# Three transformer blocks on one core: the norms sum squares with the tokens on the partitions

## The chip, the core and the metric

The kernel runs on one core of a Trainium2 chip (trn2), as one program. TensorE (PE in the profile, PEld for its weight loads), VectorE (DVE), ScalarE (ACT), GpSimd (POOL) and SyncE (SP) each work through an instruction queue of their own and wait for one another by semaphores. The metric is the device time of one execution, in microseconds, as the median of several runs.

## The reference

The reference is a chain of three blocks over 512 tokens of width 1024. The first holds two gated feed-forward layers and a mixer, with three layer norms (and a fourth over the 512 channels of its convolution); the second a mixer with a delta rule and a layer that picks experts; the third a retention and a state-space mixer and a feed-forward layer. What the change touches is the norms:

```python
def layer_norm(x, g, b):
    xf = x.astype(jnp.float32)
    mu = jnp.mean(xf, axis=-1, keepdims=True)
    var = jnp.mean(jnp.square(xf - mu), axis=-1, keepdims=True)
    y = (xf - mu) * lax.rsqrt(var + LN_EPS) * g.astype(jnp.float32) + b.astype(jnp.float32)
    return y.astype(x.dtype)

def rms_norm(x, w):
    xf = x.astype(jnp.float32)
    y = xf * lax.rsqrt(jnp.mean(xf * xf, axis=-1, keepdims=True) + EPS)
    return (y * w.astype(jnp.float32)).astype(x.dtype)
```

## The kernel before

Activations lie transposed: `x` is a tile of 128 partitions (features of a block) by 8 blocks by 512 tokens. A norm over the features is therefore a sum across partitions. The class `Norm` does it with TensorE: a product with `p.ones`, a 128x128 matrix of ones, puts the sum over the partitions into every partition of a PSUM bank, and eight blocks (four in two of the norms) accumulate there.

A norm runs in these steps. With `center`, TensorE sums the blocks of x (line 147), VectorE subtracts the mean block by block (line 189). ScalarE squares each block into a ring of four slots, or two, of `sq` (line 166); TensorE adds each squared block to the second sum as it comes (line 153), and its semaphore `sq_used` gives the slot back. Behind the last block ScalarE takes the root of the mean with eps added, 128x512 (line 170), VectorE its reciprocal in place, 128x512 (line 193), and then scales block after block by gain and reciprocal (line 200). ScalarE adds the bias (line 175) and rounds the result to the high part of a pair (line 179), VectorE subtracts for the low part (`rest`, line 71). The table that ScalarE needs for the root is loaded where another function was used before.

There are twelve such norms. Nine of them stand in front of a large product: `linear` multiplies a weight matrix, block by block from a ring that SP fills, with the activations. Each weight unit is split by VectorE into a high and a low part (`split_block`, lines 332 and 71), and each product is formed from three products of these parts. The stages that `linear` gets in `stages` are its `front`: on every engine they run ahead of the product's loop, and the first output block waits for the low parts of the last stage as they come. On VectorE the first two weight units are split before the front's stages (lines 351 to 356). In two places several norms follow one another in one front: two in front of "gm" (a layer norm, then an RMS norm that takes its result through `after`), three in front of "gates" (the 16 meta tokens, the second block's last norm, then an RMS norm of its result). Three norms stand by themselves, through `norm` and `run`: the one over the convolution's channels, the one over four blocks of `uv`, and the kernel's last.

Line 572 is not part of a norm and not changed: in the first mixer it forms 48 columns of the modulation, each a product of a 128x128 chunk of `acc`, loaded as weights, with one column of ones. Its shape is used below.

`clear_semaphores` (line 39) clears the semaphores used so far and puts a barrier of all engines; it is called between large parts.

Of the kernel before, what the change touches and what calls it, by code (L numbers as in the profile page):

```python
# [13 lines left out]
P = 128  # L14
# [63 lines left out]
class Split:  # L78
# [15 lines left out]
    def vector(self, dve):  # L94
        for k in range(self.kb):
            dve.wait_ge(self.hi_ready, k + 1)
            self.parts.rest(self.p.nc, (slice(None), k, slice(None)), self.src[:, k, :]).then_inc(self.lo_ready, 1)


class Norm:  # L100
# [7 lines left out]
    def __init__(self, p, ctx, src, dst, kb, width, eps, gain, bias=None, center=True, func=ACT.Identity,  # L108
                 parts=None, first=0, after=None, squares=None, rstd=None):
# [3 lines left out]
        halves = 1 if width <= 512 else 2  # L113
        self.spans = [(j * (width // halves), width // halves) for j in range(halves)]
# [5 lines left out]
        self.sums = p.ps(ctx, "sums", [P, 2 if center else 1, halves, 512])  # L120
        self.mean_ready, self.centered, self.sq_ready, self.sq_used, self.eps_set, self.rms_ready, self.rstd_ready, \
            self.scaled, self.done, self.hi_ready, self.lo_ready = p.sems(
                ctx, "mean_ready", "centered", "sq_ready", "sq_used", "eps_set", "rms_ready", "rstd_ready",
                "scaled", "done", "hi_ready", "lo_ready")
# [3 lines left out]

    def halved(self, ap):
        return ap if len(self.spans) == 1 else ap.rearrange("p (a t) -> p a t", a=2)  # L130

    def total(self, s):
        n = self.spans[0][1]
        return self.sums[:, s, 0, 0:n] if len(self.spans) == 1 else self.sums[:, s, :, 0:n]
# [6 lines left out]
    def tensor(self, pe):  # L141
        nc, kb = self.p.nc, self.kb
        if self.center:
            for k in range(kb):
                self.source_ready(pe, k)
                for j, (c, n) in enumerate(self.spans):
                    last = nc.tensor.matmul(self.sums[:, 0, j, 0:n], self.p.ones, self.src[:, k, c:c + n],
                                            start=(k == 0), stop=(k == kb - 1))
            last.then_inc(self.mean_ready, 1)
        for k in range(kb):  # L150
            pe.wait_ge(self.sq_ready, k + 1)
            for j, (c, n) in enumerate(self.spans):
                last = nc.tensor.matmul(self.sums[:, 1 if self.center else 0, j, 0:n], self.p.ones,  # L153
                                        self.sq[:, k % self.slots, c:c + n], start=(k == 0), stop=(k == kb - 1))
            last.then_inc(self.sq_used, 1)

    def scalar(self, act):
        nc, kb, center = self.p.nc, self.kb, self.center
        for k in range(kb):
# [22 lines left out]
    def vector(self, dve):  # L182
        nc, kb = self.p.nc, self.kb
        lag = 3 if self.dst is not None else min(2, self.slots - 1)
        nc.vector.memset(self.eps_col[:], self.eps).then_inc(self.eps_set, 1)
        if self.center:
            dve.wait_ge(self.mean_ready, 1)
            for k in range(kb):
                nc.vector.scalar_tensor_tensor(out=self.halved(self.dst[:, k, :]), in0=self.total(0), scalar=-1.0 / (kb * P),
                                               in1=self.halved(self.src[:, k, :]), op0=ALU.mult, op1=ALU.add) \  # L190
# [18 lines left out]
def run(p, stages):  # L209

    with ExitStack() as ctx:
# [13 lines left out]
        def _(dve):  # L225
            for stage in stages:
                stage.vector(dve)


def linear(p, name, w, kb, nb, x, act_out=None, dve_out=None, width=T, x_from=0, slots=RING,  # L230
# [15 lines left out]
    with ExitStack() as ctx:  # L246
# [80 lines left out]
        def _(dve):  # L327
# [23 lines left out]
            split_block(0, 0)  # L351
            if front:
                if m == 1:
                    split_block(0, 1)
                for stage in front:
                    stage.vector(dve)
# [135 lines left out]
def first_block(p, x, mod):  # L492

    nc, d = p.nc, p.dram
    with ExitStack() as ctx:
# [22 lines left out]
        with ExitStack() as c:  # L518
            mix = p.sb(c, "mix", [P, DB, T])
            with ExitStack() as c2:  # L520
# [3 lines left out]
                with ExitStack() as c3:  # L524
                    x_parts = Parts(p, c3, "x", [P, DB, T])
                    in_projection_and_modulation(p, x_parts, proj, c_cols, acc,
                                                 lambda c4: layer_norm(c4, ln1_g, ln1_b, x_parts, squares=proj[:, 0:4, :],
                                                                       rstd=proj[:, 4, :]))
# [578 lines left out]
def mixer2(p, x, mix, ln3, gain, shift, gm_norm, o_norm):  # L1107
# [3 lines left out]
    with ExitStack() as ctx:  # L1111
# [3 lines left out]
        with ExitStack() as c:  # L1115
# [12 lines left out]
            with ExitStack() as c2:  # L1128
# [9 lines left out]
                with ExitStack() as c3:  # L1138
# [834 lines left out]
def third_block(p, x):  # L1973
# [3 lines left out]
    with ExitStack() as ctx:  # L1977
# [5 lines left out]
        with ExitStack() as c:  # L1983
            mix = p.sb(c, "mix", [P, 16, T])
            with ExitStack() as c2:
                hn = Parts(p, c2, "hn", [P, DB, L3])

                def normed_tokens(c3):
# [3 lines left out]
                    return [Norm(p, c3, meta, None, DB, META, RMS_EPS, norm1, center=False, parts=hn), done,  # L1992
                            Norm(p, c3, x, None, DB, T, RMS_EPS, norm1, center=False, parts=hn, first=META, after=done)]
# [776 lines left out]
```

## Time and profile before

| | |
|---|---|
| median of 3 runs | 4787.92 us (4786.52 to 4788.14) |
| the profiled execution | 4793.84 us |
| its span, first to last instruction | 4792.0 us |
| mean granted TensorE clock in it | 0.927 of 2.4 GHz |
| TensorE busy | 4120.4 us (86%) |
| VectorE busy | 2539.7 us (53%) |
| ScalarE busy | 1050.7 us (22%) |

Durations come from the one profiled execution, which is 5.9 us longer than the median of the runs. A share of busy time is a mean over stages that have different limits; during a norm TensorE, ScalarE and VectorE work in turn on one tile. The granted clock is a share of 2.4 GHz: 1.00 is that, 0.50 is 1.2 GHz, and a value between is a mean over a stretch that had both. In a timeline a row merges equal instructions that follow one another, with the start, the time from the first's start to the last's end, and in brackets how long the engine had been idle and what ended that.

### The profile page before, as it was taken

The page shows a single profiled execution, that of the slowest core. Times are in us where ns is not written, and L with a number is a line of the kernel's source. Part 1 is how long each engine was busy: PE and PEld are TensorE (multiplying, and loading weights), DVE is VectorE, ACT ScalarE, POOL GpSimd, SP SyncE. Part 2 cuts the span into 40 slices and gives each one's busy share as a digit, 9 for nine tenths or more (in the row PEclk, how much of TensorE's full clock was granted, in tenths as well). Part 3 has the DMA queues.
Part 4 walks back from the last instruction along what each step waited for, and adds up shares of the span by engine and source line. Part 5 has one row for each costly group of instructions (what it writes and reads, how often), then busy time and mean ns, then how long its engine had stood idle before and what let it go on. Part 6 is the DMA issues. An engine that isn't in the chain of part 4 may idle for free. (4 is left out here: it accounts for less than half of the span.)

```text
span 4792.0 us, 51077 instructions
## 1 busy us (share of the span) xinstructions
PE 4120.4 (86%) x19078; PEld 3324.3 (69%) x19078; DVE 2539.7 (53%) x4398; ACT 1050.7 (22%) x1538; POOL 70.7 (1%) x21
## 2 busy tenths in 40 slices
PE   7998976899767376999999989999988876769998
PEld 6876754687555274778888868888866764756876
DVE  4545695444445645388888424444444436664433
ACT  1101131210212021123333322222222102331300
POOL 0000030000000110000000000000000000000000
PEclk9999888999989588999999999999998888889999
DMA  3223500222110002244445545555531211012222
GB/s 135 96 77 128 202 0 36 103 92 76 45 69 18 5 1 79 71 139 158 161 165 182 183 157 188 198 198 191 186 137 45 75 55 45 27 36 70 92 97 74
DMA packets 168757, 490.30 MB, mean 102 GB/s; under 512 B 16752, under 2 KB 50544, under 8 KB 165880
## 3 DMA queue, kind: packets, MB, share of 16 engines
q1 hardware_dynamic: 168584, 488.01, 29.8%
q8 instruction: 106, 1.74, 0.1%
q14 instruction: 67, 0.55, 0.0%
HBM read 418.74 MB, written 69.21 MB: 102 GB/s over the span
## 5 line engine op out<-in xcount | busy, mean ns | idle before, releaser
L332 DVE CAST w_hi<-w_ring 128x1024 fp32r<-128x1024 f32 (+1 forms) x336 | 238.6, 710 | 645.5 <-PE banks L297 495.8
L71 DVE TENSOR_TENSOR w_lo<-w_ring,w_hi 128x1024 fp32r<-128x1024 f32 (+1 forms) x336 | 424.5, 1264 | 11.5
L1700 PE MATMUL up_ps<-h_hi,u_hi 128*128 128x512 f32 x1024 | 407.1, 398 | 23.9 <-DVE u_lo L71 23.9
L1925 PE MATMUL out_ps<-w_hi,v_hi 128*128 128x512 f32 x1024 | 399.7, 390 | 19.2 <-DVE w_lo L71 19.2
L1700 PE MATMUL up_ps<-h_lo,u_hi 128*128 128x512 f32 x1024 | 401.5, 392 | 0.0
L1700 PE MATMUL up_ps<-h_hi,u_lo 128*128 128x512 f32 x1024 | 401.0, 392 | 0.0
L1925 PE MATMUL out_ps<-w_lo,v_hi 128*128 128x512 f32 x1024 | 399.5, 390 | 0.0
L1925 PE MATMUL out_ps<-w_hi,v_lo 128*128 128x512 f32 x1024 | 399.3, 390 | 0.0
L297 PE MATMUL banks<-x_hi,w_hi 128*128 128x512 f32 x896 | 356.5, 398 | 48.4 <-DVE x_lo L71 47.1
L71 DVE TENSOR_TENSOR v_lo<-v_ring,v_hi 128x1024 fp32r<-128x1024 f32 x128 | 156.9, 1226 | 383.3 <-ACT v_hi L1935 383.3
L297 PE MATMUL banks<-x_lo,w_hi 128*128 128x512 f32 x896 | 354.5, 396 | 0.0
L297 PE MATMUL banks<-x_hi,w_lo 128*128 128x512 f32 x896 | 354.2, 395 | 0.0
L71 DVE TENSOR_TENSOR u_lo<-u_ring,u_hi 128x1024 fp32r<-128x1024 f32 x128 | 156.3, 1224 | 240.1 <-ACT u_hi L1715 239.7
L297 PE MATMUL banks<-h_hi,w_hi 128*128 128x512 f32 x576 | 235.5, 409 | 51.5 <-DVE w_lo L71 26.9
L297 PE MATMUL banks<-hn_hi,w_hi 128*128 128x264 f32 (+1 forms) x704 | 186.3, 324 | 84.9 <-DVE w_lo L71 77.4
L1715 ACT ACTIVATE u_hi<-u_ring 128x1024 fp32r<-128x1024 f32 x128 | 135.5, 1059 | 556.5 <-PE up_ps L1700 549.2
L297 PE MATMUL banks<-hidden_hi,w_hi 128*128 128x512 f32 x608 | 239.1, 393 | 20.0 <-DVE w_lo L71 20.0
L1935 ACT ACTIVATE v_hi<-v_ring 128x1024 fp32r<-128x1024 f32 x128 | 135.7, 1060 | 505.5 <-PE out_ps L1925 490.1
L1700 PEld LDWEIGHTS up_ps<-h_hi,u_hi 128*128 128x128 f32 x1024 | 194.3, 190 | 66.0 <-DVE u_lo L71 27.4
L297 PE MATMUL banks<-hidden_lo,w_hi 128*128 128x512 f32 x608 | 238.4, 392 | 0.0
L297 PE MATMUL banks<-hidden_hi,w_lo 128*128 128x512 f32 x608 | 238.3, 392 | 0.0
L297 PEld LDWEIGHTS banks<-x_hi,w_hi 128*128 128x128 f32 x896 | 169.6, 189 | 94.5 <-DVE w_lo L71 30.1
(475 smaller groups left out, 7617.1 us busy)
## 6 DMA issues: line engine op xcount, KB each, us to landing
u_ring<-peer_u SPq DMA_DIRECT2D x128, 512.0 KB, 4.0
v_ring<-peer_v SPq DMA_DIRECT2D x128, 512.0 KB, 3.8
w_ring<-w_in SPq DMA_DIRECT2D x104, 512.0 KB, 3.6
w_ring<-ffn_up SPq DMA_DIRECT2D x88, 512.0 KB, 3.5
peer_acts<-act_ring SPq DMA_DIRECT2D x128, 256.0 KB, 4.3
peer_gates<-staging SPq DMA_DIRECT2D x16, 2048.0 KB, 9.1
gate_ring<-peer_gates SPq DMA_DIRECT2D x16, 2048.0 KB, 11.9
act_ring<-peer_acts SPq DMA_DIRECT2D x128, 256.0 KB, 4.0
```

The source lines that it names most:

```text
L71: return nc.vector.tensor_tensor(self.lo[at], value, self.hi[at].bitcast(F32), ALU.subtract)
L297: last = nc.tensor.matmul(banks[:, j, s, 0:n], a[:, u % 2, k, :], b[:, g * kg + k, x_from + c:x_from + c + n], start=(g == 0 and k == 0 an ...
L332: nc.vector.tensor_copy(w_parts.hi[:, u % 2], ring[:, u % slots]).then_inc(hi_ready, 1)
L1700: last = nc.tensor.matmul(up_ps[:, n % 3, :], a[:, n % 2, k, :], b[:, k, :], start=(k == 0 and part_ == 0), stop=(k == DB - 1 and part_ == 2))
L1715: nc.scalar.activation(w.hi[:, n % 2], ring[:, n % RING3], ACT.Copy).then_inc(hi_ready, 1)
L1925: last = nc.tensor.matmul(out_ps[:, b, :], a[:, n % 2, b * P:b * P + P], r[:, n % 2, :], start=(n == 0 and part == 0), stop=(n == NKEYS - ...
L1935: nc.scalar.activation(v.hi[:, n % 2, :], ring[:, n % RING3, :], ACT.Copy).then_inc(v_hi_ready, 1)
```

## The change

The squares are now the stationary operand. Each squared block is cut into chunks of 128 tokens, each chunk is loaded as weights and multiplied by one column of ones, so that the sums come out with the tokens on the partitions: four columns of 128. The root and the reciprocal are of these four columns. VectorE multiplies the identity matrix by each of the four columns into `spread`, 128x512, and one product of ones with `spread` puts the reciprocals back into every partition, in PSUM, where the scaling reads them.

A root of one column, `warm`, stands at the head of ScalarE's part of a norm, behind a wait for the eps column. VectorE's part takes a function `between`, called behind the centring and ahead of the wait for the root; `linear` hands its first weight splits to the last stage of the front there. In front of "gates" the three norms share one PSUM tile. One more clearing of semaphores stands ahead of the delta rule.

```diff
@@ class Split
+    def vector(self, dve, between):
         for k in range(self.kb):
             dve.wait_ge(self.hi_ready, k + 1)
             self.parts.rest(self.p.nc, (slice(None), k, slice(None)), self.src[:, k, :]).then_inc(self.lo_ready, 1)
+        between()
@@ class Norm: __init__
+        self.chunks = [(t, min(P, width - t)) for t in range(0, width, P)]
-        self.rstd = p.sb(ctx, "rstd", [P, width])[:] if rstd is None else rstd
+        self.warm = p.sb(ctx, "warm", [P, 1])
+        self.root = p.sb(ctx, "root", [P, NC])
+        self.spread = p.sb(ctx, "spread", [P, width])
+        self.sums = p.ps(ctx, "sums", [P, 2, 512]) if sums is None else sums
@@ tensor
         for k in range(kb):
             pe.wait_ge(self.sq_ready, k + 1)
-            for j, (c, n) in enumerate(self.spans):
-                last = nc.tensor.matmul(self.sums[:, 1 if self.center else 0, j, 0:n], self.p.ones,
-                                        self.sq[:, k % self.slots, c:c + n], start=(k == 0), stop=(k == kb - 1))
+            for c, (t, n) in enumerate(self.chunks):
+                last = nc.tensor.matmul(self.sums[0:n, 1, c:c + 1], self.sq[:, k % self.slots, t:t + n], self.p.ones[:, 0:1],
+                                        start=(k == 0 and c == 0), stop=(k == kb - 1 and c == len(self.chunks) - 1),
+                                        skip_group_check=True)
             last.then_inc(self.sq_used, 1)
+        n = self.chunks[0][1]
+        pe.wait_ge(self.spread_ready, 1)
+        nc.tensor.matmul(self.sums[:, 0, 0:width], self.p.ones[0:n, :], self.spread[0:n, :], start=True, stop=True) \
+            .then_inc(self.rstd_ready, 1)
@@ scalar
+        act.wait_ge(self.eps_set, 1)
+        nc.scalar.activation(self.warm[:], self.eps_col[:], ACT.Sqrt)
         for k in range(kb):
...
-        act.wait_ge(self.eps_set, 1)
         act.wait_ge(self.sq_used, kb)
-        nc.scalar.activation(self.halved(self.rstd), self.total(1 if center else 0), ACT.Sqrt, bias=self.eps_col[:],
+        nc.scalar.activation(self.root[0:n, 0:chunks], self.sums[0:n, 1, 0:chunks], ACT.Sqrt, bias=self.eps_col[0:n, :],
                              scale=1.0 / (kb * P)).then_inc(self.rms_ready, 1)
@@ vector
+        between()
         dve.wait_ge(self.rms_ready, 1)
-        nc.vector.reciprocal(self.rstd, self.rstd).then_inc(self.rstd_ready, 1)
+        root = self.root[0:n, 0:chunks]
+        nc.vector.reciprocal(root, root).then_inc(self.root_ready, 1)
+        dve.wait_ge(self.root_ready, 1)
+        nc.vector.tensor_tensor(self.spread[0:n, :].rearrange("p (c t) -> p c t", t=n),
+                                over(self.p.ident[0:n, 0:n].unsqueeze(1), [n, chunks, n]),
+                                over(root.unsqueeze(2), [n, chunks, n]), ALU.mult).then_inc(self.spread_ready, 1)
         dve.wait_ge(self.rstd_ready, 1)
...
                 nc.vector.scalar_tensor_tensor(out=self.out(k), in0=x[:, k, :], scalar=self.gain[:, k:k + 1],
-                                               in1=self.rstd, op0=ALU.mult, op1=ALU.mult).then_inc(self.scaled, 1)
+                                               in1=self.sums[:, 0, 0:self.width], op0=ALU.mult, op1=ALU.mult) \
+                    .then_inc(self.scaled, 1)
@@ linear: vector
-            split_block(0, 0)
-            if front:
-                if m == 1:
+            def first_weights():
+                split_block(0, 0)
+                if front and m == 1:
                     split_block(0, 1)
+            if not front:
+                first_weights()
+            else:
                 for stage in front:
-                    stage.vector(dve)
+                    stage.vector(dve, first_weights if stage is front[-1] else lambda: None)
@@ mixer2
+        p.clear_semaphores()
         delta_rule(p, qkv, ab, z, mix[:, 4:8, :], o_norm)
```

## Rows read from the trace of the kernel before

**Rows 1.** The page, busy time of each engine, with its share and its instructions.

```profile
PE 4120.4 (86%) x19078; PEld 3324.3 (69%) x19078; DVE 2539.7 (53%) x4398; ACT 1050.7 (22%) x1538; POOL 70.7 (1%) x21
```

**Rows 2.** The chain that ended last, the kernel's last norm: start, length, what.

```profile
4768.12 7.15 PE sums L153 x16
...
4775.36 0.70 ACT rstd L170
...
4776.08 3.36 DVE rstd L193
...
4779.47 5.39 DVE x L200 x8
```

**Rows 3.** Lines 170, 193 and 153: shortest, middle and longest instruction in ns.

```profile
L170 ACT ACTIVATE rstd<-sums,eps_col x11: 274/687/687, 781.4 to 4775.4; 128x512 f32<-128x512 f32 x10, 128x16 f32<-128x16 f32 x1
L170 ACT ACT_TABLE_LOAD  x5: 1283/1283/1283, 419.2 to 3591.2; - x5
...
L193 DVE RECIPROCAL rstd<-rstd x11: 253/3353/3354, 782.1 to 4776.1; 128x512 f32<-128x512 f32 x10, 128x16 f32<-128x16 f32 x1
...
L153 PE MATMUL sums<-squares,consts x144: 374/592/1223, 777.6 to 4774.7; 128*128 128x512 f32 x128, 128*128 128x16 f32 x16
```

**Rows 4.** The timeline of TensorE: the products of squares of seven norms.

```profile
411.96 7.13 PE L153 MATMUL sums<-proj,consts 128*128 128x512 f32 x16 [1.45 <-ACT proj L166]
...
777.56 3.70 PE L153 MATMUL sums<-squares,consts 128*128 128x512 f32 x8 [1.45 <-ACT squares L166]
...
860.78 9.81 PE L153 MATMUL sums<-room,consts 128*128 128x512 f32 x16 [6.74 <-ACT room L166]
...
1291.82 9.34 PE L153 MATMUL sums<-squares,consts 128*128 128x512 f32 x16 [12.20 <-ACT squares L166]
...
1363.91 5.70 PE L153 MATMUL sums<-squares,consts 128*128 128x512 f32 x8 [6.50 <-ACT squares L166]
...
1878.36 9.61 PE L153 MATMUL sums<-squares,consts 128*128 128x512 f32 x16 [8.96 <-ACT squares L166]
...
4383.85 7.53 PE L153 MATMUL sums<-squares,consts 128*128 128x512 f32 x16 [3.14 <-ACT squares L166]
```

**Rows 5.** The timeline at line 572; stretches with busy us (count) by engine, then granted clock.

```profile
579.03 20.61 PE L572 MATMUL sums<-consts,acc 128*128 128x1 f32 x96 [10.56 <-PEq L429]
...
579.00:599.60 20.60, 20.57 (x96) 20.55 (x96) 9.82 (x8) 10.17 (x8) 0.00 (x0) 0.50 0.00 1
...
1610.00:1630.00 20.00, 20.00 (x24) 7.33 (x22) 7.60 (x11) 0.00 (x0) 0.00 (x0) 0.50 0.00 1
```

**Rows 6.** Groups by line and shape, TensorE: products of 128 columns in a high-clock stretch.

```profile
L1544 PE MATMUL s_ps<-keys,qT 128*128 128x128 f32 x128 | 14.5, 276 | 1.0 <-PEq L246 1.0
```

**Rows 7.** Stretches behind the products of squares in which TensorE rests.

```profile
1301.20:1308.80 7.60, 0.00 (x0) 0.00 (x0) 6.79 (x7) 3.28 (x6) 0.00 (x0) 0.85 0.00 0
...
3605.10:3615.50 10.40, 0.00 (x0) 0.00 (x0) 8.80 (x10) 1.33 (x3) 0.00 (x0) 0.60 0.00 0
```

**Rows 8.** The timeline from 845 us: the sums of x and the centring.

```profile
845.24 8.80 PE L147 MATMUL sums<-x,consts 128*128 128x512 f32 x16 [2.25 <-PEq L42]
...
859.38 0.69 DVE L189 SCALAR_TENSOR_TENSOR x<-sums,x 128x512 f32<-128x512 f32 x1
...
859.98 4.27 DVE L189 SCALAR_TENSOR_TENSOR x<-sums,x 128x512 f32<-128x512 f32 x7
```

**Rows 9.** Groups by line and shape, VectorE: a difference of 128x512.

```profile
L71 DVE TENSOR_TENSOR x_lo<-x,x_hi 128x512 fp32r<-128x512 f32 x24 | 15.9, 686 | 2.7 <-ACT x_hi L179 2.7
```

**Rows 10.** The timeline of ScalarE from 1368 us: the table and the root.

```profile
1369.69 1.28 ACT L170 ACT_TABLE_LOAD   x1 [4.28 <-PE sums L153]
1370.98 0.69 ACT L170 ACTIVATE rstd<-sums,eps_col 128x512 f32<-128x512 f32 x1
```

**Rows 11.** The timeline of VectorE and SP from 1868 us, around a clearing of semaphores.

```profile
1869.44 0.75 DVE L383 SCALAR_TENSOR_TENSOR x<-banks,mod,x 128x512 f32<-128x512 f32 x1 [4.69 <-PE banks L297]
...
1871.89 0.33 SPq L436 DMA_DIRECT2D keys<-peer_keys  x1
```

More of the change, by code:

```diff
@@ L97, in vector @@
             self.parts.rest(self.p.nc, (slice(None), k, slice(None)), self.src[:, k, :]).then_inc(self.lo_ready, 1)
+        between()
 class Norm:
     def __init__(self, p, ctx, src, dst, kb, width, eps, gain, bias=None, center=True, func=ACT.Identity,
-                 parts=None, first=0, after=None, squares=None, rstd=None):
+                 parts=None, first=0, after=None, squares=None, sums=None):
         self.p, self.src, self.kb, self.width, self.eps = p, src, kb, width, eps
@@ L141, in tensor @@
     def tensor(self, pe):
-        nc, kb = self.p.nc, self.kb
+        nc, kb, width = self.p.nc, self.kb, self.width
         if self.center:
@@ L145, in tensor @@
                 self.source_ready(pe, k)
-                for j, (c, n) in enumerate(self.spans):
-                    last = nc.tensor.matmul(self.sums[:, 0, j, 0:n], self.p.ones, self.src[:, k, c:c + n],
-                                            start=(k == 0), stop=(k == kb - 1))
+                last = nc.tensor.matmul(self.sums[:, 0, 0:width], self.p.ones, self.src[:, k, :],
+                                        start=(k == 0), stop=(k == kb - 1))
             last.then_inc(self.mean_ready, 1)
@@ L180, in scalar, with vector @@
                     .then_inc(self.hi_ready, 1)
-    def vector(self, dve):
+    def vector(self, dve, between):
         nc, kb = self.p.nc, self.kb
+        n, chunks = self.chunks[0][1], len(self.chunks)
         lag = 3 if self.dst is not None else min(2, self.slots - 1)
@@ L188, in vector @@
             for k in range(kb):
-                nc.vector.scalar_tensor_tensor(out=self.halved(self.dst[:, k, :]), in0=self.total(0), scalar=-1.0 / (kb * P),
-                                               in1=self.halved(self.src[:, k, :]), op0=ALU.mult, op1=ALU.add) \
+                nc.vector.scalar_tensor_tensor(out=self.dst[:, k, :], in0=self.sums[:, 0, 0:self.width],
+                                               scalar=-1.0 / (kb * P), in1=self.src[:, k, :], op0=ALU.mult, op1=ALU.add) \
                     .then_inc(self.centered, 1)
+        between()
         dve.wait_ge(self.rms_ready, 1)
-        nc.vector.reciprocal(self.rstd, self.rstd).then_inc(self.rstd_ready, 1)
+        root = self.root[0:n, 0:chunks]
[4 more added lines that the diff above has]
+                                over(root.unsqueeze(2), [n, chunks, n]), ALU.mult).then_inc(self.spread_ready, 1)
         dve.wait_ge(self.rstd_ready, 1)
@@ L526, in first_block @@
                     in_projection_and_modulation(p, x_parts, proj, c_cols, acc,
-                                                 lambda c4: layer_norm(c4, ln1_g, ln1_b, x_parts, squares=proj[:, 0:4, :],
-                                                                       rstd=proj[:, 4, :]))
+                                                 lambda c4: layer_norm(c4, ln1_g, ln1_b, x_parts, squares=proj[:, 0:4, :]))
                 hgrn_and_conv(p, proj, mix, hg, cb, lb0, lb1, acc, c_cols[:, DB:], mod)
@@ L1991, in normed_tokens @@
                     done = Norm(p, c3, x, x, DB, T, RMS_EPS, final2, center=False)
-                    return [Norm(p, c3, meta, None, DB, META, RMS_EPS, norm1, center=False, parts=hn), done,
-                            Norm(p, c3, x, None, DB, T, RMS_EPS, norm1, center=False, parts=hn, first=META, after=done)]
+                    return [Norm(p, c3, meta, None, DB, META, RMS_EPS, norm1, center=False, parts=hn, sums=done.sums), done,
+                            Norm(p, c3, x, None, DB, T, RMS_EPS, norm1, center=False, parts=hn, first=META, after=done,
+                                 sums=done.sums)]
                 linear(p, "gates", d["w_in3"][24:40], DB, 16, hn, act_out=copy_out(p, mix, ACT.Silu), x_from=META,
```

21 lines of the change are left out of this document (6 added, 15 removed).

## The prediction, made before the changed kernel was run

> **What bounds the kernel now.** I read the page first: TensorE is busy for 86% of the span [rows 1], almost all of it in the large products, which the change does not touch. So the question is only what happens in the twelve norms, where TensorE, ScalarE and VectorE hand one tile to each other and nothing else runs. The chain that ended last shows one of them whole, the last norm [rows 2]: squares, then 16 products with the matrix of ones (7.15 us), the root (0.70), the reciprocal of 128x512 (3.36), then the eight scalings. From the end of the products to the first scaling it takes 4779.47 - 4775.27 = 4.20 us, and all of it is on the path. The views of the two lines [rows 3] say that this repeats: eleven roots and reciprocals of 512 columns (0.69 and 3.35 us each; one of them is listed under another tile) and one of 16 columns for the meta tokens; in five of them ScalarE loads its table (1.28 us) between the products and the root. The timeline of TensorE [rows 4] gives the products of squares norm by norm. Numbered in order of time, norms 1 to 4 start centred (sums of x ahead of the squares), 5 to 7 and 9 to 12 are not or follow another norm; norm 8 is the meta tokens'. Eight blocks take 7.13 us where the clock is up (norms 1, 4 and 12 alike, 11 with 7.53) and 9.3 to 9.8 where TensorE had stood still before and the first products run at half clock (3, 5, 7, and 9 and 10 with 9.41 and 9.71); the two norms of four blocks (2 and 6) take 3.70 and 5.70.
>
> **The change part by part.** *The products of squares.* Today a block is two passes of 512 columns. After it, the block is cut into four chunks that are loaded as weights, each with one column of ones: 4 chunks x 2 passes = 8 passes of one column. The trace already holds exactly this shape: line 572 multiplies 128x128 chunks of `acc` by one column of ones, 96 passes back to back in 20.61 us, 0.215 us each [rows 5]. And during them the granted clock is 0.50 (1.2 GHz) to the last, though TensorE is busy for 20.57 of 20.60 us. Another busy stretch did the same: 1610 to 1630 us, products of only four rows, 20.00 us busy of 20.00, clock 0.50 [rows 5]. So at low clock eight blocks cost 64 x 0.215 = 13.7 us and four 6.9. That is the main term, and I take it that a stream which does not bring the clock up for 20 us does not hold it up either. How much high clock is left over after the last product of 512 columns I read from gaps in which TensorE rests: 0.60 over 10.4 us is 2.1 us at 2.4 GHz and the rest at 1.2, 0.85 over 7.6 us is 5.3 us; these are the ends of nine gaps after norms, with a mean of 3.4 [rows 7]. I take 3.4 us. A us of high clock does the work of two (a chunk's pass takes 0.113 us there, rival A), so the products take 13.7 less what is left of these 3.4 us when they begin. Norms 1 to 4 begin about 1.45 us behind the sums of x (the idle in the first row of [rows 4]): 2.0 us left, 11.7 us, norm 2 4.9. Norm 12, behind the last dense product, I treat alike; norm 11 begins 3.1 us and a warm-up behind it: nothing left. Norms 5, 6, 7, 9 and 10 begin at low clock today and stay there. Against [rows 2, 4] that adds: norm 1 4.6, 2 1.2, 3 1.9, 4 4.6, 5 4.4, 6 1.2, 7 4.1, 9 4.3, 10 4.0, 11 6.2, 12 4.6: together 41.1 us. The bounds: with 5.3 us left it is about 11 less, with 2.1 about 6 more.
>
> *The chain behind the products.* Four columns instead of 512. From 512 to 16 columns the root falls from 0.687 to 0.274 us and the reciprocal from 3.353 to 0.253 [rows 3]; by that slope four columns cost 0.26 and 0.18. New are the product of `ident` with the four columns, 128x512 on VectorE, which the trace of before has not with two spread operands: I take 0.69, the row of a 128x512 difference from SBUF [rows 9], nothing excludes 0.2 more or less; and the product that spreads the result, two passes of 512 columns. These come at low clock by the argument above: a pass is busy for up to 1.22 us [rows 3] and the second starts 0.85 behind the first (twice the 0.43 of (7.13 - 0.59)/15 in [rows 4]): 2.07 us; at high clock 1.02. With 0.1 to the root and 0.15 for the other hand-offs the chain is 0.1 + 0.26 + 0.18 + 0.69 + 2.07 + 0.15 = 3.45 us against 4.20: 0.75 less in each of eleven norms, -8.3 us. At high clock it would be 2.4, 1.8 less. The scaling then reads PSUM in place of SBUF; I cost that at nothing, as line 189, which reads PSUM too, is no longer than line 200 [rows 2, 8] (4.27 us for seven against 5.39 for eight).
>
> *The table.* A first root of one column loads it ahead of the squares. In norms 1, 3 and 4 ScalarE stands idle while TensorE sums x, so 1.28 us goes off the path in each; in norm 6, whose block begins with the squares, it goes off behind the products and comes back ahead of the squares. -1.28 x 4 = -5.1, and +1.28 again for norm 6. Norm 8 keeps its load on the path. The warm-up itself, with its wait for the memset, I take at 0.3 us, the 0.274 of the 16-column root [rows 3], in norms 5, 6, 7 and 9 to 12, where the squares queue behind it: 2.1. Together +3.4. The Trainium skill (ScalarE: Activation LUTs, What ACT_TABLE_LOAD costs) puts a drain of about 1380 ns on top of the load. Here the load starts 0.08 us behind the products and the root 0.01 behind the load [rows 4, 10], so no such drain is seen; with it, as an estimate by that page, the sum would be 3 x 1.38 = 4 us lower.
>
> *Norm 8.* Its chunks are 16 columns, so its 3.6 us of products become bound by ScalarE's squares, and a small spread comes in: about -0.7 us, and between -1.5 and +0.5.
>
> *The order on VectorE.* In norm 3 the sums of x end at 845.24 + 8.80 = 854.04, but VectorE splits the first weights ahead of centring, which starts only at 859.38 [rows 8]. Splitting behind the centring lets it start at 854.1: -5.3 us. The splits then lie beside the products of squares, which last to 867. In norms 1 and 4 the splits ended before the sums; nothing is gained or lost, since they still end ahead of the root. What is queued behind the moved splits is the reciprocal, and SP's next weight loads wait for them; the ring already holds the first units, so I cost it at nothing. Where two norms stand in front, the splits go into the second.
>
> *The clearing of semaphores* ahead of the delta rule is a barrier more. The longest hand-over with such a call is 1871.89 - 1870.19 = 1.7 us [rows 11] with a block's own change in it; I take 0.6 and bound it by 0 and 1.7.
>
> *Sum:* 41.1 - 8.3 - 5.1 + 3.4 - 0.7 - 5.3 + 0.6 = +25.7 us. The profiled execution took 4793.8 us around its span of 4792.0, 5.9 more than the median of the runs, 4787.9; the added time is 0.5% of either. On the median: 4787.9 + 25.7 = 4814. From the bounds (the left-over clock, the spread's operands, the clearing) the forecast's own range is 4799 to 4823.
>
> **The rivals.** *A: the stream of chunks keeps the clock up as dense products do.* Then a pass costs what 128 passes of 128 columns do at high clock, 14.5/128 = 0.113 us [rows 6], eight blocks 7.2, as today, and the first term is nothing; the chain is 1.8 us shorter eleven times: 0 - 20.4 - 5.1 + 3.4 - 0.7 - 5.3 + 0.6 = -27.5, 4760 us. For it: TensorE is busy without a gap. Against it: [rows 5], twice. The Trainium skill (TensorE: Matmul & The Clock Gate, Why this matters for your kernels) advises to keep TensorE busy continuously to get past the low clock; taken at its word that is this rival, and the trace does not agree: 20.6 us without a gap at 0.50. Chance 0.05.
>
> *B: the stream doesn't raise the clock, but doesn't let it fall either.* Norms 1 to 4, 11 and 12 then keep 7.2 us (norm 3 gains 2.7) and the short chain; 5, 6, 7, 9 and 10 pay 18.0. 18.0 - 2.7 - 6 x 1.85 - 5 x 0.75 - 5.1 + 3.4 - 0.7 - 5.3 + 0.6 = -6.7: 4781 us. It decides by the clock in the last norm's products: 1.00 or 0.5. For it: no row shows a fall under such a stream that began at high clock. Against it: the same products fail to raise it. Chance 0.09.
>
> *C: the warm-up is in vain*, another table being loaded between it and the root. The loads come back: +5.1, 4819. Against it: norm 5 squares and roots behind norm 4's root with no load, five loads in twelve norms [rows 3]. Chance 0.02.
>
> **How the numbers follow.** Forecast 0.84, A 0.05, B 0.09, C 0.02. About 0.2% (9.6 us) is what can be told from no change. Faster, below 4778: A and a fifth of B: 0.07. Within: the rest of B and a twentieth of the forecast: 0.10. Slower, above 4797.5: 0.83. The range from 4797 to 4823 leaves out A, B and a few hundredths at either end of the forecast.
>
> **What would show it.** In the profile after: the products of line 153's successor at 0.5 of the clock, 11 to 14 us for eight blocks and 0.215 us a pass; 3.4 to 3.5 us from their end to the first scaling; no table load between; norm 3's centring some 5 us sooner behind its sums. Eight blocks in 7 us at 1.00 would make the forecast wrong by 20 to 50 us. A spread product at high clock would take 1 us off each norm; a VectorE product well above 0.7 us would add as much.

## The result, and the profile after

The changed kernel takes 4813.41 us (median of 5 runs, 4808.60 to 4815.27) against 4788.14 (5 runs, 4786.52 to 4789.63): a ratio of 1.0051, 95% interval 1.0037 to 1.0066. The forecast was 4814 in a range from 4797 to 4823, and slower with a chance of 0.83. The profiled execution took 4813.4 us around a span of 4811.6.

The page's row of busy time, against [rows 1]: TensorE is 63 us longer busy, VectorE 27 us less.

```profile
PE 4183.3 (87%) x19582; PEld 3420.3 (71%) x19582; DVE 2512.9 (52%) x4410; ACT 1047.2 (22%) x1550; POOL 70.6 (1%) x21
```

The chain that ended last, again the last norm (start, length, what), against [rows 2]:

```profile
4784.18 11.06 PE sums L147 x64
...
4795.27 0.27 ACT root L171
...
4795.56 0.19 DVE root L197
...
4795.77 0.70 DVE spread L199
...
4796.52 2.09 PE sums L153 x2
...
4798.63 5.36 DVE x L208 x8
```

The products of squares (line 147 now) take 11.06 us in place of 7.15, and from their end at 4795.24 to the first scaling it is 3.39 us in place of 4.20. The timeline of TensorE for norms 1, 2, 3, 6 and 7, against [rows 4]:

```profile
407.88 10.67 PE L147 MATMUL sums<-consts,proj 128*128 128x1 f32 x64 [1.45 <-ACT proj L168]
773.26 3.99 PE L147 MATMUL sums<-consts,squares 128*128 128x1 f32 x32 [1.44 <-ACT squares L168]
850.84 13.08 PE L147 MATMUL sums<-consts,room 128*128 128x1 f32 x64 [1.45 <-ACT room L168]
1361.97 6.99 PE L147 MATMUL sums<-consts,squares 128*128 128x1 f32 x32 [7.85 <-ACT squares L168]
1870.73 13.81 PE L147 MATMUL sums<-consts,squares 128*128 128x1 f32 x64 [8.27 <-ACT squares L168]
```

Norms 5, 7, 9 and 10 all take 13.81 us: 64 passes, the first's start to the last's 0.214 us apart on average, which is the 0.215 of line 572 in [rows 5]. Windows show the clock (columns: stretch and its length, busy us with instructions in brackets for PE, PEld, DVE, ACT and POOL, granted clock, DMA share, GB/s). Two from the last norm's products, one from norm 7's and one from its spreading product in the last norm:

```profile
4784.20:4786.20 2.00, 2.00 (x18) 2.00 (x19) 0.00 (x0) 2.00 (x5) 0.00 (x0) 1.00 0.00 0
4788.20:4790.20 2.00, 2.00 (x11) 2.00 (x11) 0.00 (x0) 0.63 (x1) 0.00 (x0) 0.50 0.00 0
1870.80:1884.50 13.70, 13.70 (x64) 13.65 (x64) 3.75 (x4) 3.95 (x7) 0.00 (x0) 0.50 0.65 229
4796.50:4798.60 2.10, 2.07 (x2) 0.50 (x2) 0.00 (x0) 0.00 (x0) 0.00 (x0) 0.50 0.00 0
```

The last norm begins at 2.4 GHz, with 18 passes in 2 us, and falls to 1.2 GHz with 11 in 2 us, while TensorE is busy throughout. In norm 7 the clock is at 1.2 GHz for all 13.7 us.

I cut every trace at the same places: a norm's stretch runs from the end of the last product ahead of it to the start of the first product behind it (for the last one, to the end of the span). All are worked out from the timeline of TensorE; "2" is a second trace of the same kernel.

| us | before | before 2 | after | after 2 |
|---|---|---|---|---|
| norm 1 | 31.0 | 30.9 | 32.3 | 32.4 |
| norm 2 | 45.7 | 46.1 | 44.9 | 45.2 |
| norm 3 | 36.6 | 36.6 | 32.5 | 32.0 |
| norms 4, 5 | 51.8 | 51.8 | 57.0 | 57.0 |
| norm 6 | 21.0 | 21.0 | 21.5 | 21.7 |
| norm 7 | 25.8 | 25.4 | 28.5 | 28.5 |
| norms 8 to 10 | 62.3 | 62.3 | 67.8 | 67.8 |
| norm 11 | 17.2 | 18.8 | 22.1 | 22.7 |
| norm 12 | 25.6 | 25.6 | 29.4 | 31.9 |
| all norms | 316.9 | 318.5 | 335.9 | 339.3 |
| ahead of norm 1 | 397.1 | 397.0 | 393.1 | 393.6 |
| between norms 10 and 11 | 748.4 | 746.3 | 755.8 | 754.0 |
| the other stretches | 3329.6 | 3323.1 | 3326.8 | 3330.5 |

The norms are 19.9 us longer (means of two), and the rest 6 us, with a gain of 3.7 ahead of norm 1, a loss of 7.5 between norms 10 and 11 and one of 2.3 in the other stretches.

### The profile page after: what moved, and what is told of

Same layout as the page of the kernel before. It is cut to its first block and busy times, and to the rows that moved or that the text cites. A ratio compares the mean times of both kernels' runs of the same rounds, so it can differ in the third digit from the quotient of the medians.

```text
span 4811.6 us, 52110 instructions
## 1 busy us (share of the span) xinstructions
PE 4183.3 (87%) x19582; PEld 3420.3 (71%) x19582; DVE 2512.9 (52%) x4410; ACT 1047.2 (22%) x1550; POOL 70.6 (1%) x21
## 5 line engine op out<-in xcount | busy, mean ns | idle before, releaser
L1938 PE MATMUL out_ps<-w_hi,v_hi 128*128 128x512 f32 x1024 | 399.2, 390 | 20.8 <-DVE w_lo L71 20.8
L306 PE MATMUL banks<-h_hi,w_hi 128*128 128x512 f32 x576 | 235.4, 409 | 36.8 <-DVE w_lo L71 25.4
L1713 PEld LDWEIGHTS up_ps<-h_hi,u_hi 128*128 128x128 f32 x1024 | 194.0, 189 | 66.9 <-DVE u_lo L71 28.4
L1938 PEld LDWEIGHTS out_ps<-w_hi,v_hi 128*128 128x128 f32 x1024 | 192.6, 188 | 61.3 <-DVE v_lo L71 21.2
```

Source lines behind the costliest of these rows:

```text
L306: last = nc.tensor.matmul(banks[:, j, s, 0:n], a[:, u % 2, k, :], b[:, g * kg + k, x_from + c:x_from + c + n], start=(g == 0 and k == 0 an ...
L1713: last = nc.tensor.matmul(up_ps[:, n % 3, :], a[:, n % 2, k, :], b[:, k, :], start=(k == 0 and part_ == 0), stop=(k == DB - 1 and part_ == 2))
L1938: last = nc.tensor.matmul(out_ps[:, b, :], a[:, n % 2, b * P:b * P + P], r[:, n % 2, :], start=(n == 0 and part == 0), stop=(n == NKEYS - ...
```

## The experiments

My theory: the one-column products do not keep TensorE's clock up, and that alone costs more than all the rest gives. The rivals: the moved splits, the early root or something in the layout costs it; or the clock has to do with the alternation of weight loads and passes and not with the one column. Medians are compared with runs of before on the same chip.

**e1_dense**: the products, root and reciprocal of before; the order, the early root and the clearing of after.

```diff
-                last = nc.tensor.matmul(self.sums[0:n, 1, c:c + 1], self.sq[:, k % self.slots, t:t + n], self.p.ones[:, 0:1],
...
+            last = nc.tensor.matmul(self.sums[:, 1, 0:width], self.p.ones, self.sq[:, k % self.slots, :],
...
```

> The products of squares, the root and the reciprocal go back to the form of before (ones held, 512 columns moved, 128x512 root and reciprocal); the early root for the table, the moved weight splits and the extra clearing stay. Theory (the one-column products are the whole loss): the trace of after shows eleven products of squares longer by 38.7 us together and eleven chains shorter by 0.8 us, so this kernel comes to 4813.4 - 38.7 + 8.9 = 4784, some 4 us under the kernel before; the products take 7.1 us in norms 1, 4 and 12 again and 9.3 to 9.7 in norms 5, 7, 9 and 10. Rival (the loss lies in the order or the early root, or in the layout of memory): the products come back to their length and the time stays above 4795 us.

Measured: 4785.77 us, 0.9997 of before (0.9987 to 1.0006). The norms' stretches sum to 306.8 us. The last norm's products are at 7.13 again:

```profile
4755.65 7.13 PE L146 MATMUL sums<-squares,consts 128*128 128x512 f32 x16 [1.95 <-ACT squares L162]
```

So the loss lies in the products with their chain, 27 us of it by the medians; the norms' stretches differ by 335.9 - 306.8 = 29.1 us, where the theory had 38.7 - 8.9 = 29.8. What is left of the change wins 2 us by the medians, less than the 4 expected and within the interval of nothing; by its trace the norms are 10 us shorter than before's, but that execution, 4781.67 us, is the fastest of its eleven.

**e2_order**: the first weight splits ahead of the front's stages again, all else as after.

```diff
-            if not front:
-                first_weights()
-            else:
+            first_weights()
+            if front:
                 for stage in front:
-                    stage.vector(dve, first_weights if stage is front[-1] else lambda: None)
+                    stage.vector(dve, lambda: None)
```

> The changed kernel with the first weight splits ahead of the front's stages again. Theory: only norm 3 feels it; its centring starts 5.3 us behind the sums of x in place of 0.1, and the time goes from 4813.4 to 4818 or 4819 us. Rival (the moved splits cost something elsewhere, by weight loads that start later): the time falls below 4813, or rises by less than 2 us.

Measured: 4834.05 us, 1.0099 (1.0084 to 1.0115): 20.6 us slower than after, not 5. Norm 3 has its 5.9 us (38.4), but norm 7 takes 35.9 in place of 28.5, norm 11 29.9 in place of 22.1, norms 8 to 10 70.8 in place of 67.8. The timeline of norm 7:

```profile
1885.17 0.69 DVE L341 CAST w_hi<-w_ring 128x1024 fp32r<-128x1024 f32 x1 [10.21 <-DMA w_ring<-peer_wq]
...
1888.93 0.06 DVE L187 MEMSET eps_col<- 128x1 f32 x1
1889.04 0.20 ACT L160 ACTIVATE warm<-eps_col 128x1 f32<-128x1 f32 x1 [63.97 <-DVE eps_col L187]
```

The early root waits for an eps column that VectorE sets only behind the splits, and these wait for the weights to land; the squares queue behind the root. So the early root and the moved splits depend on each other, a coupling I had not seen when I costed them apart. It gave a new test.

**e5_order_eps**: as e2_order, with the eps columns set ahead of the splits.

```diff
...
+            for stage in front:
+                if isinstance(stage, Norm):
+                    stage.early = True
+                    nc.vector.memset(stage.eps_col[:], stage.eps).then_inc(stage.eps_set, 1)
             first_weights()
```

> As e2_order (first weight splits ahead of the front's stages), but the eps columns of all norms of the front are set ahead of the splits, so that the early root no longer stands behind the weights' landing. Theory (of e2_order's 20.6 us, 5 are the centring of norm 3, and the rest is the early root, which waits in norms 7, 8 and 11 for an eps column queued on VectorE behind the splits): norm 7 falls from 35.9 back to about 28.5 us, norm 11 from 29.9 to about 22.1, norms 8 to 10 from 70.8 to about 67.8, norm 3 stays at 37 to 38.4, and the time is 4817 to 4822 us. Rival (the splits themselves are in the way): it stays at 4828 us or more.

Measured: 4819.92 us, 1.0069 (1.0055 to 1.0083). Norm 7 is at 28.4 us, norm 11 at 22.7, norms 8 to 10 at 68.3; norm 3 stays at 38.5:

```profile
844.22 8.80 PE L142 MATMUL sums<-x,consts 128*128 128x512 f32 x16 [2.28 <-PEq L42]
...
854.56 0.69 DVE L343 CAST w_hi<-w_ring 128x1024 fp32r<-128x1024 f32 x1 [10.40 <-DMA w_ring<-ffn_up]
...
858.30 4.87 DVE L193 SCALAR_TENSOR_TENSOR x<-sums,x 128x512 f32<-128x512 f32 x8
```

The sums end at 853.02, the centring starts 5.28 us later. The theory holds: the moved splits are worth 5.3 us in norm 3, and the rest of what e2 lost in the norms was the early root behind them.

**e3_no_warm**: after without the early root.

```diff
-        act.wait_ge(self.eps_set, 1)
-        nc.scalar.activation(self.warm[:], self.eps_col[:], ACT.Sqrt)
...
+        act.wait_ge(self.eps_set, 1)
         act.wait_ge(self.sq_used, kb)
```

> The changed kernel without the early root of one column. Theory: the table's 1.28 us come back between products and root in norms 1, 3 and 4 (3.8 us), in norm 6 the load moves from ahead of the squares to behind the products, and 0.2 us of the early root go in norms 6, 7 and 9 to 12 (1.2 us): 4813.4 + 3.8 - 1.2 = 4816 us, with five loads in the trace, four of them between products and root. Rival (the early root holds up the squares by more than its own length): the time falls below 4813.

Measured: 4817.84 us, 1.0064 (1.0050 to 1.0078). Norms 1, 3 and 4 with 5 are longer by 1.5, 1.0 and 1.3 us (33.8, 33.4, 58.3), the others within 0.4 us of after's first trace: the loads come back where they were expected, and no other norm moves. The two medians alone don't tell e3 from after, as their intervals overlap; this reading rests on the stretches.

**e4_wide**: 128 columns of ones behind each chunk, the same 64 loads and passes.

```diff
-                last = nc.tensor.matmul(self.sums[0:n, 1, c:c + 1], ..., self.p.ones[:, 0:1],
+                last = nc.tensor.matmul(self.sums[0:n, 1, c * P:(c + 1) * P], ..., self.p.ones,
...
-        nc.scalar.activation(..., self.sums[0:n, 1, 0:chunks], ACT.Sqrt, ...
+        nc.scalar.activation(..., self.sums[0:n, 1, 0:(chunks - 1) * P + 1:P], ACT.Sqrt, ...
```

> The changed kernel with 128 columns of ones in place of one behind each chunk of squares: the same 64 weight loads and 64 passes, and the root reads every 128th column of the bank. Theory 1 (the granted clock falls because a pass moves one column): the clock rises to 1.00 in these products or stays there, eight blocks take 7 to 10 us in place of 10.7 to 13.8, the product that spreads the result takes 1 us in most norms, and the time falls to between 4765 and 4785 us. Theory 2 (the alternation of weight loads and short passes holds the clock down, whatever a pass moves): the clock stays at 0.50, a pass takes 0.215 us or up to 0.23, and the time is between 4813 and 4826 us.

Measured: 4763.35 us, 0.9948 (0.9935 to 0.9962): faster than both kernels, by 24 and 50 us, and 1.7 us below the range of theory 1. Norm 1's products, two windows from norm 7's products (early and late) and the spreading product of the last norm:

```profile
407.86 7.41 PE L147 MATMUL sums<-consts,proj 128*128 128x128 f32 x64 [1.45 <-ACT proj L168]
...
1846.70:1848.70 2.00, 2.00 (x10) 2.00 (x11) 0.00 (x0) 1.40 (x3) 0.00 (x0) 0.50 0.83 297
1852.00:1856.00 4.00, 4.00 (x38) 4.00 (x37) 0.92 (x1) 1.26 (x2) 0.00 (x0) 1.00 0.83 258
4749.30:4750.30 1.00, 1.00 (x2) 0.23 (x2) 0.00 (x0) 0.00 (x0) 0.00 (x0) 1.00 0.00 0
```

A pass that moves 128 columns takes 0.105 us (4.00/38) where one that moves a single column takes 0.214, since the clock is now at 2.4 GHz: it starts at 1.2 in norm 7, with 10 passes in 2 us, and rises under the stream. At the same clock a pass costs about the same with one column (0.111 us at 2.4 GHz, from the 18 in 2 us above) as with 128. The spread takes 1.12 us in place of 2.08 in all eleven norms of 512 tokens. So theory 1 holds, and the alternation of loads and passes is not what holds the clock. The Trainium skill (TensorE: Matmul & The Clock Gate, Why this matters for your kernels) advises to keep TensorE busy continuously to get past the low clock; here two streams without a gap differ: in norm 7 the granted clock is 0.50 throughout with one column, and with 128 it begins at 0.50 and reaches 1.00.

**e6_clears**: nine clearings ahead of the delta rule.

```diff
+        for _ in range(9):
             p.clear_semaphores()
```

> The changed kernel with nine clearings of semaphores ahead of the delta rule in place of one. In the trace of after the stretch from the end of the copy to ab to the issue of the next load is 1.47 us, in that of before, without a clearing, 0.50. Theory (one clearing costs 0.97 us): the stretch becomes 1.47 + 8 x 0.97 = 9.2 us. Rival (what was added is a start-up of the next part, paid once): it stays below 4 us.

Measured: 4813.97 us in a single run. The copy to `ab` and the next load in e6:

```profile
1531.72 1.21 DVE L1166 COPY ab<-ab_ps 4x1024 f32<-4x1024 f32 x1 [23.79 <-PE ab_ps L1159]
...
1537.02 0.34 SPq L449 DMA_DIRECT2D small<-delta_small  x1
```

The stretch is 1537.02 - 1532.93 = 4.09 us, against the 1.47 of after. That is 0.33 for each of the eight, fits neither number, and the test was ill made: `clear_semaphores` empties its own list of semaphores, so from the second call on there is nothing left to clear, and the eight price the barrier. The first one's 0.97 us stands from the traces of before and after (1.47 - 0.50).

**e8_wide_bf16 and e9_column_bf16**: the squares rounded to bf16, with 128 columns and with one. Their low bits are left out of the sums. The edit shown is that of e9:

```diff
+    def rounded(self, k):
+        return self.sq[:, k % self.slots, :].bitcast(mybir.dt.bfloat16)[:, 0:self.width]
...
-                last = nc.tensor.matmul(..., self.sq[:, k % self.slots, t:t + n], self.p.ones[:, 0:1],
+                last = nc.tensor.matmul(..., self.rounded(k)[:, t:t + n], self.p.ones.bitcast(mybir.dt.bfloat16)[:, 1:2],
...
-            nc.scalar.activation(self.sq[:, k % self.slots, :], (self.dst if center else self.src)[:, k, :], ACT.Square) \
+            nc.scalar.activation(self.rounded(k), (self.dst if center else self.src)[:, k, :], ACT.Square) \
```

> e4_wide with the squares rounded to bf16 as they are written (their low bits are left out), so that a chunk is one pass and not two: 32 passes of 128 columns for eight blocks. Theory (in e4_wide the products are bound by TensorE's passes): the products become bound by the eight squares of 0.63 us, which end 5.0 us behind the first, so eight blocks take 5 to 6 us in place of 7.4 to 10.5, eleven norms win 1 to 4 us each, and the time falls from 4763 to between 4730 and 4752 us. Rival (with TensorE waiting between the blocks the clock stays low, and the product that spreads takes 2.08 us again): between 4752 and 4765 us.

> The changed kernel (one column of ones) with the squares rounded to bf16 (their low bits are left out): 32 passes in place of 64. Theory (the price is a pass with its weight load at low clock, 0.215 us each): eight blocks take 32 x 0.215 = 6.9 us at clock 0.50, the chain behind them stays 3.39 us, and eleven norms win 55 us together: 4758 us. Rival (the load of a chunk of 128x128 bytes costs by its width, so half of fp32's pass): the products are bound by the squares, 5 to 6 us, and the time is 4740 to 4750 us.

Measured: 4732.11 us (0.9883, 0.9868 to 0.9898) and 4733.08 us (0.9883, 0.9868 to 0.9898). For e8 the theory's time holds, but the clock went the rival's way in eight norms of eleven: the spread takes 1.12 us in norms 5, 9 and 12 only, and 1.97 to 2.08 in the others. For e9 I was wrong by 25 us, and by 7 even against the rival: a pass with its load at low clock is not 0.215 us, an fp32 one is. The line's weight loads and passes (shortest, middle, longest in ns), a window from norm 11's products, then norm 11:

```profile
L150 PEld LDWEIGHTS sums<-consts,squares x264: 85/104/119, 773.7 to 4716.6; 128*128 128x128 bf16 x128, 128*16 128x16 bf16 x4
L150 PE MATMUL sums<-consts,squares x264: 163/165/188, 773.7 to 4716.6; 128*128 128x1 bf16 x128, 128*16 128x1 bf16 x4
```

```profile
4331.00:4333.00 2.00, 0.98 (x17) 0.73 (x16) 0.91 (x2) 1.77 (x4) 0.00 (x0) 0.50 0.36 145
```

```profile
4332.82 0.27 PE L150 MATMUL sums<-consts,squares 128*128 128x1 bf16 x4 [0.26 <-ACT squares L171]
4333.13 0.27 ACT L174 ACTIVATE root<-sums,eps_col 128x4 f32<-128x4 f32 x1 [0.36 <-PE sums L150]
4333.93 0.69 DVE L344 CAST w_hi<-w_ring 128x1024 fp32r<-128x1024 f32 x1
4334.65 1.23 DVE L71 TENSOR_TENSOR w_lo<-w_ring,w_hi 128x1024 fp32r<-128x1024 f32 x1
4335.79 0.17 DVE L200 RECIPROCAL root<-root 128x4 f32<-128x4 f32 x1
...
4336.74 2.08 PE L156 MATMUL sums<-spread,consts 128*128 128x512 f32 x2 [3.65 <-DVE spread L202]
```

Four chunks are through in 0.27 us, (0.27 - 0.165)/3 = 0.035 us apart, six times closer than in fp32 for half the passes; TensorE waits for ScalarE's squares. The Trainium skill (TensorE: Matmul & The Clock Gate, Weight-path perf modes) states that a fast weight load is on for 128 weights of any type but fp32; the loads of 104 ns against 333 (the middle one of after's `squares` at line 147) fit that, though no run here shows the mode itself. The granted clock is 0.50 in the window, and the spread behind it takes 2.08 us: the clock is low, and the products are cheap all the same. And a new bound is seen: root done at 4333.40, reciprocal at 4335.79, since the two moved splits lie ahead of it on VectorE. In norms 1, 3 and 11 TensorE waits 3.6 us for the spread in place of 1.29, in norm 7 3.15.

**e10_second_split**: e9 with the second split behind the product that fills `spread`.

```diff
+            def second_weights():
+                if front and m == 1:
+                    split_block(0, 1)
...
                                 over(root.unsqueeze(2), [n, chunks, n]), ALU.mult).then_inc(self.spread_ready, 1)
+        behind()
```

> e9_column_bf16 with the second weight split moved on: only the first unit is split ahead of the reciprocal, the second behind the product of identity and the four columns, beside TensorE's spread. In e9 TensorE waits 3.6 us for that VectorE product in norms 1, 3, 7 and 11 in place of 1.29, since the two splits (3.8 us) end behind the root. Theory: the second split (1.9 us) lies beside the spread of 2.08 us, and four norms win 1.9 us each: 4733.1 - 7.5 = 4725.6 us. Rival (the second unit is then late for the product behind the norm, or the scaling waits for the split): 4730 us or more.

Measured: 4726.86 us, 0.9870 (0.9855 to 0.9885), the lowest median of all, though its interval overlaps those of e8 and e9. Norm 11 again:

```profile
4328.61 0.26 ACT L175 ACTIVATE root<-sums,eps_col 128x4 f32<-128x4 f32 x1 [0.36 <-PE sums L151]
4329.24 0.17 DVE L201 RECIPROCAL root<-root 128x4 f32<-128x4 f32 x1
...
4330.06 0.68 DVE L346 CAST w_hi<-w_ring 128x1024 fp32r<-128x1024 f32 x1
4330.19 2.07 PE L157 MATMUL sums<-spread,consts 128*128 128x512 f32 x2 [1.62 <-DVE spread L203]
```

The stretches of norms 1, 3, 7 and 11 fall by 1.0, 1.9, 1.7 and 2.0 us against e9: 6.5 of the 7.5 expected, and 6.2 in the medians.

**e11_dense_bf16**: e1_dense with rounded squares.

```diff
-            last = nc.tensor.matmul(..., self.p.ones, self.sq[:, k % self.slots, :],
+            last = nc.tensor.matmul(..., self.p.ones.bitcast(mybir.dt.bfloat16)[:, 1:2 * P:2], self.rounded(k),
```

> e1_dense (ones held, 512 columns moved, 128x512 root and reciprocal) with the squares rounded to bf16 (their low bits are left out). It tells what the tokens on the partitions are worth when the products are cheap. Theory: the products end with the squares, as in e9_column_bf16, and only the chain differs, 4.20 us in place of 3.39 in seven norms and some 0.3 more where the splits end last (norms 1, 3, 7, 11): 4733.1 + 7 x 0.8 + 4 x 0.3 = 4740 us. Rival (the dense products keep the clock up for the products behind the norm): 4733 us or less.

Measured: 4746.00 us, 0.9913 (0.9899 to 0.9926). With cheap products the tokens on the partitions are worth about 13 us by the medians, more than the 7 expected; the norms' stretches differ by 6.8 (268.6 against 261.8), as expected. The two profiled executions, 4741.95 and 4734.86 us, differ by 7 as well, so the other 6 lie in the spread of the runs.

**before_again and after_again**: both kernels once more, for a second trace.

> The kernel before, once more, for a second trace. By the first traces the stretches of the norms differ by 19.0 us between before and after, and one clearing adds 1.0; the medians differ by 25.3. Theory (what differs is in the stretches without a norm, which move by several us from trace to trace): the norms' stretches come out within 2 us of the first trace's sum (which is 316.9 us with the last one), and the stretches ahead of norm 1, between norms 6 and 7 and between norms 10 and 11, 397.1, 491.0 and 748.4 us in the first trace, move by 3 to 8 us, the first two downward. Rival (the first trace of before had short norms by a lucky clock, above all norm 11 with 17.2 us): the norms' sum is 3 us or more above the first trace's or below it.

> The changed kernel once more, for a second trace beside that of before on the same chip. Theory: the norms' stretches come out within 2 us of the first trace's sum, 335.9 us, their difference to before at 17 to 22 us, and the medians differ by 20 to 27 us. Rival (the first traces' norms were not typical): the norms' difference is 23 us or more.

Measured: 4788.00 us (0.9998, 0.9989 to 1.0007) and 4816.21 us (1.0053, 1.0039 to 1.0067). Of before's norms only norm 11 moved by more than half a us, 17.2 to 18.8, and after's moved by 3.4, more than the 2 expected, 2.5 of it in the last norm; both differences, 19.0 and 20.8, lie in the theory's 17 to 22. The medians differ by 28.2 (27.1 from the runs of before beside them), a little over its 20 to 27. Between norms 6 and 7 before moved from 491.0 to 485.1, as expected; between norms 10 and 11 by 2.1 only. But the stretch ahead of norm 1 did not move, 397.1 and 397.0 against 393.1 and 393.6. I had put that down to chance, and it is the change.

## Why the prediction was right, and where its sum was not

**The main term** was right in kind and 2.4 us too large: the eleven products grew by 38.7 us, not 41.1 (3.5, 0.3, 3.3, 3.6, 4.5, 1.3, 4.2, 4.4, 4.1, 5.6 and 3.9 in norms 1 to 7 and 9 to 12). The mis-sized number is the high clock left over: I took 2.0 us in norms 1 to 4 and 12. With 0.111 us a pass at high clock (2.0/18) and 0.214 at low, 11.06 us for 64 passes are 2.8 us at high clock, and norms 1, 2 and 4 had 3.1 to 3.3. Norm 3 had 0.7 only; why it differs I can't say. Nor is it one number: in after_again the last norm's products take 13.37 us, and over their first 3 us (4787.5 to 4790.5) the granted clock is 0.58, where after has 1.00. Rivals A and B fall with the clock of 0.50. A's price, 4760 us, was good: e4_wide, in which the clock does come up, took 4763. (Its sum takes 1.85 us for the chain at high clock, where 4.20 - 2.40 is 1.80; that is 0.6 us in A and 0.3 in B.)

**The chain** behind the products: 3.39 us for 3.45, with root 0.27, reciprocal 0.19, VectorE's product 0.70 and spread 2.09 as put; -8.9 us for -8.3.

**The table** is loaded ahead of the squares in norms 1, 3 and 4, and e3_no_warm loses 1.5, 1.0 and 1.3 us there. The early root takes 0.20 us, not 0.3, which is 0.7 us less in seven norms. Rival C falls: all five loads stand ahead of the squares, at the early root's line, norm 8's too (3584.1).

```profile
L160 ACT ACTIVATE warm<-eps_col x12: 186/203/203, 399.0 to 4783.4; 128x1 f32<-128x1 f32 x12
L160 ACT ACT_TABLE_LOAD  x5: 1283/1283/1283, 397.7 to 3584.1; - x5
```

**The order on VectorE** was right for norm 3: 5.28 us by e5_order_eps for 5.3. It was incomplete elsewhere. The change hands the splits to the last stage of every front, and four fronts hold no norm but a `Split`: the first layer, and the three output products of the mixers. I had not gone through them. In the first layer, before and then after:

```profile
23.05 0.69 DVE L332 CAST w_hi<-w_ring 128x1024 fp32r<-128x1024 f32 x1 [23.05 <-DMA w_ring<-ffn_up]
...
26.79 4.90 DVE L71 TENSOR_TENSOR x_lo<-x,x_hi 128x512 fp32r<-128x512 f32 x8
...
36.14 0.69 DVE L332 CAST w_hi<-w_ring 128x1024 fp32r<-128x1024 f32 x1 [4.46 <-PE banks L297]
```

```profile
14.20 4.91 DVE L71 TENSOR_TENSOR x_lo<-x,x_hi 128x512 fp32r<-128x512 f32 x8 [14.20 <-ACT x_hi L92]
22.36 0.69 DVE L341 CAST w_hi<-w_ring 128x1024 fp32r<-128x1024 f32 x1 [3.26 <-DMA w_ring<-ffn_up]
...
32.43 0.69 DVE L341 CAST w_hi<-w_ring 128x1024 fp32r<-128x1024 f32 x1 [6.25 <-PE banks L306]
```

The eight low parts now lie ahead of the weights' landing, and the third split comes 10.07 us behind the first in place of 13.09: 3.0 us won. In the last mixer's output product it goes the other way:

```profile
4286.02 0.69 DVE L332 CAST w_hi<-w_ring 128x1024 fp32r<-128x1024 f32 x1 [4.54 <-DMA w_ring<-w_out]
...
4289.75 9.71 DVE L71 TENSOR_TENSOR mix_lo<-mix,mix_hi 128x512 fp32r<-128x512 f32 x16
...
4304.66 0.69 DVE L332 CAST w_hi<-w_ring 128x1024 fp32r<-128x1024 f32 x1 [3.34 <-PE banks L297]
```

```profile
4289.48 9.72 DVE L71 TENSOR_TENSOR mix_lo<-mix,mix_hi 128x512 fp32r<-128x512 f32 x16 [1.32 <-ACT mix_hi L92]
4299.13 0.68 DVE L341 CAST w_hi<-w_ring 128x1024 fp32r<-128x1024 f32 x1
...
4314.64 0.69 DVE L341 CAST w_hi<-w_ring 128x1024 fp32r<-128x1024 f32 x1 [3.48 <-PE banks L306]
```

Here the weights land 4 us behind their issue (4281.96 before, 4288.66 after) and now wait for sixteen low parts; the fourth split is 25.98 us behind the issue in place of 22.70. In the second traces it is 25.28 for 21.57. So 3.3 to 3.7 us are lost, and in the other two fronts the later splits come within 1.2 us of before. The runs with the old order bear both out: in e2_order and e5_order_eps the stretch ahead of norm 1 is 396.3 and 396.5 us again, and the last mixer's fourth split comes 21.57 and 21.62 us behind the issue. Two terms that I lacked nearly cancel.

**Norm 8** was worth -1.5 us with the entry to its part, the lower end of its bounds. **The clearing** cost 0.97 for 0.6.

**The sum**: 25.7 us were forecast, of them 25.1 in the norms. The products (2.4), the chain (0.6), the early root (0.7) and norm 8 (0.8) came in 4.5 us lower together, and by the traces the norms gave 19.9. The clearing took 1.0, the `Split` fronts about 0. Some 4 us more lie between norms 10 and 11, at the head of the third block's products of `kT` and `qT` (line 2128 in after). Their first 12 us, before and then after, in columns as above:

```profile
3923.30:3935.30 12.00, 12.00 (x27) 4.46 (x27) 4.33 (x8) 0.60 (x1) 0.00 (x0) 0.81 0.00 0
```

```profile
3924.40:3936.40 12.00, 12.00 (x17) 4.15 (x18) 2.64 (x5) 0.00 (x0) 0.00 (x0) 0.50 0.00 0
```

The clock comes up later there in after. From the first of these products to the first sum of squares behind them it is 57.9 and 58.1 us in the two traces of before, 61.8 in both of after and 61.9 in e3_no_warm. But in e6_clears, whose code there is after's, it is 57.1, with a clock of 0.88 over the first 12 us. So it does not come with the change every time, and its cause stays open. The medians say 25.3 (18 to 32) and 27.1. That the predicted time fits closer than its terms do is luck: the 4.5 us too much in the norms stood in for these 4, which no term of the sum had.

## What to carry over

Before a reduction is turned round so that the data become weights and one column moves, look in the same trace for a stretch of that shape and read its granted clock: 96 such products at line 572 told the main term of this change to 6%. If the shape is wanted, give each pass more columns (e4_wide: the same loads at a higher clock, 50 us less than after), or, where the sums may lose the squares' low bits, a type whose loads are short (e9_column_bf16, another 30). And when an edit moves work in a helper that many stages call, go through every caller, and through what waits for an instruction that is queued behind the moved one: here four fronts and one eps column were missed.

## What the hardware showed that was not expected

More work in a pass made it shorter: 0.105 us with 128 columns, 0.214 with one. It is the clock: at 2.4 GHz a pass of one column took 0.111. A bf16 chunk came every 0.035 us where an fp32 one took two passes of 0.214 each, at a granted clock of 0.50 in both. A barrier with nothing to clear took 0.33 us, the clearing with it 0.97.
